# Activations loaded ahead of the weights, a key panel first, and two buffers for the memory tokens

**Profile.** How to read it: one execution, slowest core, us unless ns; L and a number is a source line. 1 busy time by engine, 2 the same in 40 slices (tenths; PEclk the granted TensorE clock), 3 DMA queues, 4 the chain that set the end, 5 groups by cost and what they waited for, 6 DMA issues and landing times.

```text
span 831.2 us, 8689 instructions; the slowest of 8 cores (819.7 to 831.2 us)
## 1 busy us (share of the span) xinstructions
PE 644.5 (78%) x3767; PEld 352.9 (42%) x3767; DVE 227.3 (27%) x316; ACT 155.0 (19%) x236; POOL 96.6 (12%) x71
## 2 busy tenths in 40 slices
PE   3599999799999995999999666666666566666662
PEld 0378778669879972657932111111111111111110
DVE  3833598745542435434210000000000000000002
ACT  3322433134341223134220000000000000000002
POOL 4402134130221405000000000000000000000000
PEclk9699999989998998999979999999999999999998
DMA  8999989996864677899999999999999999999990
GB/s 267 333 300 320 324 274 303 329 228 218 269 219 151 203 213 268 297 337 337 345 333 338 337 347 344 338 341 344 347 332 345 340 345 335 344 343 343 337 329 26
DMA packets 38208, 249.88 MB, mean 301 GB/s; under 512 B 4669, under 2 KB 4813, under 8 KB 10582
## 3 DMA queue, kind: packets, MB, share of 16 engines
q1 hardware_dynamic: 32346, 228.66, 82.2%
q0 software_dynamic: 5536, 20.41, 7.7%
q10 hardware_dynamic: 288, 0.25, 0.1%
HBM read 247.56 MB, written 1.74 MB: 300 GB/s over the span
## 4 chain that ended last, share of the span: by engine, by line
DMA 49%; PE 40%; DVE 7%; ACT 2%; issue 0%; SPq 0%; ACTq 0%; DVEq 0%; POOLq 0%
DMA raw<-weights_dram 44%; PE bank L1104 8%; PE bank L1105 8%; PE bank L1106 8%; PE bank L1074 4%; PE bank L1089 3%; PE bank L1083 3%; DVE xl L874 2%; DMA more_pages<-kc_dram,idx 2%; DMA mem_raw<-mem_fm_dram 1%; DMA x_raw<-x_fm_dram 1%; DVE ml L836 1%; PE bank L1247 1%; DVE s_raw L792 1%; DVE lo L758 1%; DVE x_tok L848 1%
## 5 line engine op out<-in xcount | busy, mean ns | idle before, releaser
L1083 PE MATMUL bank<-raw,xa 128*34 128x512 f32 x704 | 167.8, 603 | 83.0 <-DMA raw<-weights_dram 83.0
L1104 PE MATMUL bank<-xh,whi 128*128 128x258 f32 x448 | 132.9, 297 | 5.1 <-DVE lo L758 5.0
L1106 PE MATMUL bank<-xh,lo 128*128 128x258 f32 x448 | 129.5, 289 | 0.0
L1105 PE MATMUL bank<-xl,whi 128*128 128x258 f32 x448 | 129.4, 289 | 0.0
L1083 PEld LDWEIGHTS bank<-raw,xa 128*34 128x34 f32 x704 | 35.7, 112 | 206.3 <-DMA raw<-weights_dram 143.8
L1089 PE MATMUL bank<-raw,hid_t 128*34 128x512 f32 x352 | 84.1, 599 | 48.6 <-DMA raw<-weights_dram 48.6
L758 DVE TENSOR_TENSOR lo<-raw,whi 128x2048 fp32r<-128x2048 f32 x36 | 83.1, 2308 | 52.1 <-ACT whi L537 51.9
L1104 PEld LDWEIGHTS bank<-xh,whi 128*128 128x128 f32 x448 | 87.9, 196 | 16.0 <-DVE lo L758 8.2
L1105 PEld LDWEIGHTS bank<-xl,whi 128*128 128x128 f32 x448 | 88.1, 197 | 0.1
L1106 PEld LDWEIGHTS bank<-xh,lo 128*128 128x128 f32 x448 | 87.7, 196 | 0.0
L537 ACT ACTIVATE whi<-raw 128x2048 fp32r<-128x2048 f32 x36 | 68.8, 1912 | 68.7 <-DMA raw<-weights_dram 65.0
(11 more groups left out here) (263 smaller groups left out, 571.1 us busy)
## 6 DMA issues: line engine op xcount, KB each, us to landing
raw<-weights_dram SPq DMA_DIRECT2D x212, 1024.0 KB, 31.9
x_raw<-x_fm_dram SPq DMA_DIRECT2D x4, 516.0 KB, 13.9
mem_raw<-mem_fm_dram POOLq DMA_DIRECT2D x2, 1024.0 KB, 9.1
cc<-cc_dram SPq DMA_DIRECT2D x1, 1153.0 KB, 11.3
s<-s_dram SPq DMA_DIRECT2D x1, 512.0 KB, 12.4
o_sts_dram<-s POOLq DMA_DIRECT2D x1, 512.0 KB, 3.3
cmk<-cmk_dram SPq DMA_DIRECT2D x1, 512.0 KB, 8.3
cmv<-cmv_dram SPq DMA_DIRECT2D x1, 512.0 KB, 9.6
```

The costliest lines, as they stand in the source:

```text
L1083: last = mm(out[HALVES[t], :], xa[:, 2 * i + j, :], raw[:, 512 * b:512 * b + 512], start=i == 0 and j == 0, stop=i == 7 and j == 1)
L1104: mm(out, whi[:, hs, cols], th[:, b, 0:n], start=b == 0, stop=False)
L1105: mm(out, whi[:, hs, cols], tl[:, b, 0:n], start=False, stop=False)
L1106: last = mm(out, los[s][:, cols], th[:, b, 0:n], start=False, stop=b == C - 1)
```

**Timings so far.**

| stretch, us | PE busy | VectorE busy | GpSimd busy | granted PE clock | DMA share | GB/s |
|---|---|---|---|---|---|---|
| 10 to 20 | 6.28 | 5.61 | 7.06 | 0.88 | 0.95 | 317 |
| 20 to 30 | 5.59 | 10.00 | 9.61 | 0.61 | 1.00 | 350 |
| 60 to 80 | 20.00 | 8.88 | 5.97 | 1.00 | 1.00 | 317 |
| 140 to 160 | 19.47 | 18.18 | 3.68 | 1.00 | 1.00 | 320 |
| 160 to 180 | 15.48 | 8.43 | 8.55 | 0.83 | 0.97 | 291 |
| 200 to 220 | 20.00 | 8.83 | 3.85 | 1.00 | 0.63 | 204 |
| 320 to 340 | 10.68 | 17.19 | 10.87 | 0.74 | 0.62 | 245 |
| 400 to 600 | 145.70 | 11.78 | 1.27 | 0.97 | 1.00 | 341 |

**Reference program.**

```python
def rmsnorm(x, g):
    xf = x.astype(jnp.float32)
    y = xf * lax.rsqrt(jnp.mean(xf * xf, axis=-1, keepdims=True) + RMS_EPS)
    return (y * g.astype(jnp.float32)).astype(x.dtype)

def mixer_inputs(h, w_in, b_f, w_g2, b_g):
    z = h @ w_in                                       # 2048 -> all of the below
    fq, fk, fv, ff, gq, gk, gv, gr, gg = jnp.split(z, idx, axis=-1)
    fox_logf = jax.nn.log_sigmoid((ff + b_f).astype(jnp.float32))   # 8 columns
    gla_logalpha = jax.nn.log_sigmoid(gg @ w_g2 + b_g) / GLA_TAU    # 16 columns
    ...

def memory_kv(mem, g_mem, w_k, w_v):
    m = rmsnorm(mem, g_mem)
    return (m @ w_k).reshape(B, M, X_HEADS, X_HEAD_DIM), (m @ w_v).reshape(B, M, X_HEADS, X_HEAD_DIM)

xp = xp + mixer_output(o_f, o_g, gr, g_gla_head[l], w_out[l], xp.dtype)
xp = xp + cross_attn(rmsnorm(xp, g_cross[l]), mk, mv, w_xq[l], w_xo[l])
xp = xp + swiglu(rmsnorm(xp, g_ffn[l]), w_ffn_gate[l], w_ffn_up[l], w_ffn_down[l])
```

**Modification.** The activations are loaded ahead of all weights. The item order begins with a key panel and takes one panel and two query items in turn, instead of four query items first. The squares of the prompt and of the memory move from GpSimd to ScalarE, and their sums over feature blocks to TensorE. The narrow projections (24 columns) use the raw activations in 16 unsplit passes ahead of item 0, where there were 48 split passes at item 12. The memory's second half gets its own buffer, so both halves can be loaded ahead. The first two key pages wait for the first item's use instead of the eleventh's; the next two wait for the squares' sum as well.

```diff
-    out = some("qr", 0, 4)
-    for n in range(2):
-        out += [panels[n]] + some("qr", 4 + 2 * n, 6 + 2 * n)
-    out.append(panels[2])
-    for n in range(12):
-        out += [("qr", 8 + n), panels[3 + n]]
+    out = []
+    for n in range(6):
+        out += [panels[n]] + some("qr", 2 * n, 2 * n + 2)
+    out.append(panels[6])
+    for n in range(8):
+        out += [("qr", 12 + n), panels[7 + n]]
...
-KEY_STEPS, VALUE_STEPS = [16 + 14 * j // PAGES for j in range(PAGES)], range(36, 36 + PAGES // 2)
-X_AFTER = (0, 0, 1, 1)
-MEM_STEPS = (OUT0, OUT0 + 1, OUT0 + 4, OUT0 + 5)
+KEY_STEPS, VALUE_STEPS = [17 + 13 * j // PAGES for j in range(PAGES)], range(36, 36 + PAGES // 2)
+MEM_STEPS = (OUT0, OUT0 + 1, OUT0 + 2, OUT0 + 3)
...
-            sp.dma_start(flat(x_own), io["x_own"]).then_inc(S("own_in"), 16)
             x_fm = io["x_fm"].rearrange("p (a b) -> p a b", a=C)
+            for g in range(4):
+                sp.dma_start(x_raw[:, 4 * g:4 * g + 4, :], x_fm[:, 4 * g:4 * g + 4, :]).then_inc(S(f"x_in{g}"), 16)
+                if g == 0:
+                    sp.dma_start(flat(n_raw), io["w_narrow"]).then_inc(S("narrow_in"), 16)
             for w in range(ITEMS):
...
-            for g in range(4):
-                pool.wait_ge(S(f"x_in{g}"), 16)
-                xs, sq = x_raw[:, 4 * g:4 * g + 4, :], x_sq[:, 4 * g:4 * g + 4, :]
-                ch.link(pool.tensor_tensor(sq, xs, xs, ALU.mult))
-                if g:
-                    ch.link(pool.tensor_tensor(x_sq[:, 0:4, :], x_sq[:, 0:4, :], sq, ALU.add))
-            add_blocks(x_sq)
...
-            pool.wait_ge(S("w_used"), 11)
+            pool.wait_ge(S("w_used"), 1)
             for j in range(PAGES):
                 fetch_keys(j)
...
-            for i in range(2):
-                pool.wait_ge(S("mem_used" if i else "vp_used"), i or PAGES // 2)
-                pool.dma_start(mem_raw.rearrange("p a c t -> p (a c t)"), io["mem_fm"][:, ITEM * i:ITEM * (i + 1)]).then_inc(S("mem_in"), 16)
-                ...
-                for q in (2 * i, 2 * i + 1):
-                    ch.link(pool.tensor_tensor(m_sq[:, 4 * q:4 * q + 4, :], mem_blocks(q), mem_blocks(q), ALU.mult))
-                    if q:
-                        ch.link(pool.tensor_tensor(m_sq[:, 0:4, :], m_sq[:, 0:4, :], m_sq[:, 4 * q:4 * q + 4, :], ALU.add))
-            add_blocks(m_sq)
+            for i in (1, 0):
+                pool.wait_ge(S("fox_o" if i else "vp_used"), 1 if i else PAGES // 2)
+                pool.dma_start(flat((mem_more if i else mem_raw).rearrange("p a c t -> p a (c t)")), io["mem_fm"][:, ITEM * i:ITEM * (i + 1)]
+                               ).then_inc(S(f"mem_in{i}"), 16)
...
+            def squares(g):
+                act.activation(x_sq[:, 4 * g:4 * g + 4, :], x_raw[:, 4 * g:4 * g + 4, :], ACT.Square).then_inc(S("x_sq"), 1)
...
+            def narrow(g):
+
+                if g == 0:
+                    pe.wait_ge(S("n_gain"), 1)
+                pe.wait_ge(S(f"x_in{g}"), 16)
+                for t in range(4):
+                    last = mm(bank[3][OWN * t:OWN * t + OWN, 0:T], n_gain[:, 4 * g + t, :], x_raw[:, 4 * g + t, :], start=g == 0, stop=g == 3)
+                if g == 3:
+                    last.then_inc(S("nar_ps"), 1)
+
+            def square_sums(g):
+                if g == 0:
+                    pe.wait_ge(S("head_in"), 16)
+                pe.wait_ge(S("x_sq"), g + 1)
+                for t in range(4):
+                    last = mm(bank[4][OWN * t:OWN * t + OWN, 0:T], ones[:, 0:OWN], x_sq[:, 4 * g + t, :], start=g == 0, stop=g == 3)
+                if g == 3:
+                    last.then_inc(S("sq_ps"), 1)
...
+                if w - 2 in MEM_STEPS:
+                    q = MEM_STEPS.index(w - 2)
+                    pe.wait_ge(S("mem_sq"), q + 1)
+                    pe.wait_ge(S("vt_sb"), 2 * H)
+                    for t in range(4):
+                        last = mm(bank[6][OWN * t:OWN * t + OWN, 256:512], ones[:, 0:OWN], m_sq[:, q % 2, t, :], start=q == 0, stop=q == 3)
+                    last.then_inc(S("msq_ps"), 1)
```

More of the change, by code:

```diff
@@ L46 @@
 RANK = 16
-NARROW = 40
+NARROW = 32
 LEVELS = 5
@@ L88 @@
 OUT0, XQ0, MV0, XO0, GU0, DN0 = POS["out", 0], POS["xq", 0], POS["mv", 0], POS["xo", 0], POS["gu", 0], POS["dn", 0]
-KEY_STEPS, VALUE_STEPS = [16 + 14 * j // PAGES for j in range(PAGES)], range(36, 36 + PAGES // 2)
-X_AFTER = (0, 0, 1, 1)
-MEM_STEPS = (OUT0, OUT0 + 1, OUT0 + 4, OUT0 + 5)
+KEY_STEPS, VALUE_STEPS = [17 + 13 * j // PAGES for j in range(PAGES)], range(36, 36 + PAGES // 2)
+MEM_STEPS = (OUT0, OUT0 + 1, OUT0 + 2, OUT0 + 3)
 STATE_STEPS = [POS["out", 9] + h for h in range(GH)]
-JOINS = {POS["out", 11]: (SLOTS, (("mem_used", 2), ("x_acc", 2))), POS["xq", 0]: (SLOTS + 1, (("st_ps", GH),)),
+JOINS = {POS["out", 11]: (SLOTS, (("x_split", 6), ("mem_sq", 2))), POS["xq", 0]: (SLOTS + 1, (("st_ps", GH),)),
          POS["xq", 1]: (SLOTS + 2, (("st_ps", GH),)), GU0 + 1: (SLOTS + 3, (("states_out", 16 * (1 + GH)), ("gla_own", 1))),
@@ L132 @@
 K_ID, K_ONE, K_LATER, K_PAGES, K_ROW, K_EPS = 0, P, 2 * P, 3 * P, 3 * P + 2 * PAGES, 3 * P + 2 * PAGES + 1
-K_HEAD, K_HALF = K_EPS + 1, K_EPS + 5
-K_ALL = K_HALF + 2
+K_HEAD, K_HALF, K_SUM = K_EPS + 1, K_EPS + 5, K_EPS + 7
+K_ALL = K_SUM + 32 + H
 def shared_constants():
@@ L151, in shared_constants @@
         k[:, K_HEAD + c] = row == 4 * (tile % 2) + c
+    for i in range(RANK + H):
+        k[:, K_SUM + i + (RANK if i >= RANK else 0)] = row == i
     return k
@@ L237, in build @@
     more_pages = tile("more_pages", KV0 + H * T * 4, 2, H * P)
-    m_sq = tile("m_sq", KV0, C, MEM)
+    m_sq, mem_more = tile("m_sq", KV0, 2, C // 4, MEM), tile("mem_more", KV0 + H * T * 4, 2, C // 4, MEM)
     mkT, mv_tok = tile("mkT", KV0, XH, MEM), tile("mv_tok", KV0 + XH * MEM * 4, 2, XH * P)
@@ L266, in build @@
     lev_m = tile("lev_m", G0 + 10560, LEVELS + 1, OWN)
-    n_raw, n_hi, n_lo = (tile(n, G0 + i * 2560, C, NARROW, dt=dt) for i, (n, dt) in enumerate((("n_raw", f32), ("n_hi", f32r), ("n_lo", f32r))))
+    n_raw, n_gain, n_sum = tile("n_raw", G0, C, NARROW), tile("n_gain", G0 + 2048, C, NARROW), tile("n_sum", G0 + 4096, T)
     g_ex = tile("g_ex", G0 + 7680, 2, 512)
@@ L350, in gain @@
             return gains[:, which, b:b + n].rearrange("p (a b) -> p a b", b=1).broadcast_to([P, n, width])
-        HEAD_IN, PARAM_IN = 16 * 2, 16 * 3
-        QR_BANKS = (1, 2, 5, 5, 2)
+        HEAD_IN, PARAM_IN = 16 * 2, 16 * 2
+        QR_BANKS = (5, 2, 5, 5, 2)
         OUT_BANKS, XO_BANKS, DN_BANKS, GU_BANKS, TURN_BANKS = (2, 3), (0, 1), (5, 6), (7, 0), (3, 1)
@@ L390, in mem_blocks @@
         def mem_blocks(q):
-            return mem_raw[:, q % 2]
+            return (mem_raw if q < 2 else mem_more)[:, q % 2]
         @block.sync
@@ L399, in load @@
                 sp.dma_start(raws[slot_of(w)], io["weights"][w]).then_inc(S(arrival(w)[0]), 16)
-            sp.dma_start(flat(x_own), io["x_own"]).then_inc(S("own_in"), 16)
             x_fm = io["x_fm"].rearrange("p (a b) -> p a b", a=C)
+            for g in range(4):
+                sp.dma_start(x_raw[:, 4 * g:4 * g + 4, :], x_fm[:, 4 * g:4 * g + 4, :]).then_inc(S(f"x_in{g}"), 16)
+                if g == 0:
+                    sp.dma_start(flat(n_raw), io["w_narrow"]).then_inc(S("narrow_in"), 16)
             for w in range(ITEMS):
-                for g in range(4):
-                    if w != X_AFTER[g] + 1:
-                        continue
-                    sp.dma_start(x_raw[:, 4 * g:4 * g + 4, :], x_fm[:, 4 * g:4 * g + 4, :]).then_inc(S(f"x_in{g}"), 16)
+                if w == 1:
+                    sp.dma_start(flat(x_own), io["x_own"]).then_inc(S("own_in"), 16)
                 if w == 8:
-                    for dst, src in ((flat(n_raw), "w_narrow"), (small, "small"), (w17, "w17")):
+                    for dst, src in ((small, "small"), (w17, "w17")):
                         sp.dma_start(dst, io[src]).then_inc(S("param_in"), 16)
                 if w == 20:
-                    sp.wait_ge(S("x_acc"), 1)
+                    sp.wait_ge(S("ss_ps"), 1)
                     sp.dma_start(cc, io["cc"]).then_inc(S("cc_in"), 16)
@@ L416, in _ @@
                 if w == POS["out", 14]:
-                    sp.wait_ge(S("x_acc"), 2)
+                    sp.wait_ge(S("x_split"), 8)
+                    sp.wait_ge(S("mem_sq"), 4)
                     sp.dma_start(flat(cmk), io["cmk"]).then_inc(S("cm_in"), 16)
@@ L467, in fetch_keys @@
                     pool.wait_ge(S("x_split"), 4)
-                    pool.wait_ge(S("x_acc"), 1)
+                    pool.wait_ge(S("ss_ps"), 1)
                 pool.indirect_dma_start(key_buffer(j), None, io["kc"], bass.IndirectOffsetOnAxis(ap=idx[:, j:j + 1], axis=0)
@@ L601, in turned_keys @@
                 act.activation(flat(kfT[:, h]), bank[5][:, 256:512], copy).then_inc(S("kfT_sb"), 1)
-            act.dma_start(flat(gains), io["gains"]).then_inc(S("head_in"), 16)
```

(92 more changed lines are left out.)

**Estimate beforehand.** TensorE's order was taken to set the pace up to about 300 us, weight transfers later. Start 10 plus memory stage 8 made 18 us, 830 to 812 us, range 802 to 821; faster by over 0.2% 0.92.

**After the run.** The edit saved 1.4% of the run time.

The kernel now takes 817.64 us (median of 4 runs, 816.13 to 819.38) against 829.44 us before: ratio 0.9862, 95% interval 0.9837 to 0.9887, so 11.8 us less. The profiled execution took 818.52 us, with a span of 816.7 us on its slowest core.

What follows compares the result with a forecast made beforehand.

Steps and rivals of the forecast that it cites:

- the start: Kernel start: first panel 17 us earlier, 7.4 us back, 6 us won, 3 us added; 13 us, counted as 10.
- the memory stage: Memory stage: second load's wait and 7.48 us split go; TensorE idled only 9.8 us, minus 2 for sums: 8 us.
- Both slow splits: VectorE splits, start and memory: slow ones read as GpSimd running beside them; activation split 18.16 us to about 6.5.
- the term of the first panel: Kernel start: with faster split, activations and one panel loaded first, panel 0 starts at 19 us, 17 us earlier.
- The other terms of the start: Start: four query items cost 7.4 us, the narrow product's 16 passes win 6 us, square sums add about 3 us.
- 3 had been allowed: Start: 13 us counted as 10, as DMA is nearly full from 40 to 180 us and four key pages come early.
- The strongest way to slower: Early pages and activations starve panels two and three, memory squares delay output items, last key page later: about 834 us; slower 0.05.
- The failed step: Up to about 300 us TensorE's order sets the pace; microseconds removed before then are DMA idle time and reach the end.

Runs made afterwards that it cites:

- the start alone: The kernel after with its memory stage put back as before (one buffer for both halves, squares on GpSimd): 826.75 us, ratio 0.9950.

**Why the prediction was right in direction and too large.**

The kernel became 11.8 us faster (829.44 to 817.64, ratio 0.9862) where 18 had been forecast, as 10 for the start and 8 for the memory stage. Main cause: TensorE is kept waiting less in two places of the stretch that it paces, by the memory stage (5.6 us with that part alone) and by the start (4.3 us with that part alone). Those two figures, 9.9 us together, are means over the cores at full clock, by which the whole change took 10.2 us. Each gain was there, and each was worth less than forecast.

**Both slow splits came from GpSimd's squares, as forecast.** A split is the VectorE instruction that takes the rounded part off the activations or memory tokens. Without GpSimd's squares, the 16 splits of the activations took 482 ns each instead of 1209, and the last four splits of the memory no longer cost 7.48 us. With the old memory stage put back into the new kernel the 7.48 us returned; with the two loads merely made serial, GpSimd's squares still gone, those splits took 0.48 us each. Busy times of the kernel before by stretch (PE, PEld, DVE, ACT, POOL, granted clock, DMA share, GB/s) show who ran when:

```profile
300.00:308.00 8.00, 8.00 (x57) 5.44 (x54) 4.04 (x10) 3.70 (x10) 0.00 (x0) 0.99 0.95 297
308.00:320.00 12.00, 11.54 (x57) 5.29 (x56) 1.30 (x3) 0.50 (x2) 1.04 (x2) 0.87 0.98 294
320.00:330.00 10.00, 0.68 (x3) 0.68 (x4) 8.76 (x6) 3.97 (x10) 9.60 (x6) 0.74 0.63 263
```

With GpSimd idle (300 to 308 us) a split took about 0.48 us; with GpSimd 9.60 of 10 us busy, about 1.9. The Trainium skill, page "SBUF — State Buffer", section "Who interferes with whom", says that a VectorE instruction with two SBUF inputs contends with a GpSimd instruction that reads SBUF. The traces agree with it by the 482 and 1209 ns above.

**The start: the term of the first panel was mis-sized.** The start of the first panel was put at 19 us, 17 earlier; it came at 22.8, 13.2 earlier. The split of the activations was counted as the last thing to be ready, with the data there at once; but the DMA moved only 188 GB/s in the first 10 us, the activations were in at 14.9 us, and the first panel's weights, queued behind them, at 18.3. Rounding and splitting those took until 22.58 (busy times of the kernel after, in the same order):

```profile
0.00:10.00 10.00, 0.51 (x8) 0.20 (x8) 0.69 (x1) 2.63 (x5) 1.82 (x8) 1.00 0.71 188
10.00:20.00 10.00, 3.84 (x32) 0.61 (x24) 6.72 (x16) 8.16 (x15) 0.91 (x1) 1.00 0.99 335
```

The other terms of the start held: four query items moved behind the first panel (4 x 1.84 us), square sums of 1.88 us plus 0.63, and 6 us saved by the shorter narrow product make 3.9 us; TensorE idled 3.1 us more up to the 15th panel (4.58 against 1.43, mean of the eight cores), where 3 had been allowed. That is 7.0 of the 8.0 us lost between the first and the 15th panel; where the last 1.0 us went was not traced. 5.2 us were left there, and 4.3 at the end with the start alone. No run took the start apart, so what the faster splits, the earlier activations and the new order are each worth is not shown.

**The strongest way to slower was half seen.** The early key pages were feared to starve the second and third panels. They do hold up the fourth, whose weights took 14.79 us to land; with the pages held back to the eleventh item the fifth panel ended 3.4 us earlier. But that moved the pause and made it larger: TensorE's waits from 36 to 200 us rose from 4.6 to 7.2 us, mean of the cores, and the 15th panel came 3.7 us later. The last key page, feared to come later still, was issued at 145.0 us and landed in 13.1, against 146.0 and 17.0 before. The Trainium skill, page "DMA: Bandwidth & Descriptors", section "Issuing engines are not separate DMA queues", says that transfers started by different engines interleave on the same 16 DMA engines. The landing times agree: with pages and weights under way together, weight loads took 14.8 and 21.6 us from issue to landing, and on one core the load for the fourth panel took 11.2 us beside the pages and 5.0 with the pages held back.

**The memory stage: the wait was right, its way to the end was not.** The forecast was 8 us, from 9.8 us of TensorE's idle time less 2 for the new sums; from 280 to 330 us TensorE now waits 0.6 us in all on the slowest core, so the squares on ScalarE hold nothing up there, and the first memory panel came 8.8 us earlier relative to the last prompt panel. The failed step is the sentence that microseconds taken out before 300 us are DMA idle time removed and should reach the end. Between the first and the third memory panel, 4.2 of the 8.8 us were lost again (34.8 us instead of 30.6): an output item takes TensorE 1.84 us, while its 1 MB takes 3.1 us at the 338 GB/s measured from 320 to 340 us; so the wait for the third panel's weights grew from 9.84 us on the slowest core to 14.77. The DMA engines show it: taking out 9.8 us of TensorE's waiting took out only about half as much idle time of theirs. Before, then after, from the last prompt panel to the first memory panel and on to the third, on the slowest cores (columns as above; the last but one is the DMA share):

```profile
298.60:345.40 46.80, 36.70 (x211) 22.44 (x212) 24.68 (x32) 14.00 (x28) 11.91 (x8) 0.85 0.80 269
345.40:375.00 29.60, 29.26 (x175) 16.32 (x175) 8.99 (x13) 8.16 (x14) 2.17 (x4) 1.00 1.00 333
```

```profile
288.90:325.70 36.80, 36.48 (x244) 21.76 (x245) 17.92 (x32) 17.85 (x32) 0.54 (x1) 0.95 0.89 282
325.70:362.00 36.30, 31.04 (x175) 18.12 (x174) 8.96 (x12) 8.14 (x14) 2.18 (x4) 0.91 1.00 342
```

As a mean of the eight cores the DMA engines are busy for 67.5 us of the two stretches in both kernels, and idle for 8.8 us before and 4.3 after, all of it in the first: the 4.5 us less are what the stage won by the third panel (76.3 to 71.7 us). Two runs agree that this is a trade with the weights: the new sums done three times, 3.5 us of added TensorE work, delayed the third panel by 1.7 us, and the two memory loads made serial, 4.2 us of delay, delayed it by 1.8, each with a standard error of 0.8 to 1.0 us. Of the two means, two buffers and no GpSimd squares, each brings the first memory panel forward by about 4.3 us (45.4 to 41.2 without the squares, 41.2 to 36.9 with both buffers in use).

**What stays open.** In the traces of before and after the start's lead grows by 3.0 us between the 15th and the 28th panel. All eight cores of before show a granted TensorE clock of 0.5 (1.2 GHz) for 6.8 us, from 252 to 260 us on, and none of after does; the code there is the same, and in both kernels TensorE's only pause from 200 us to that place is one of 1.2 us. In other runs cores of one kernel differ by the same 3 us (with the two memory loads made serial, six cores took 104.5 us from the 15th to the 28th panel, and two took 107.5). Of the cores of all profiled executions that had kept the full clock up to 200 us but for short spells, 9 of 10 with the old start and 6 of 42 with the new one have the lower clock at that place. So the new start may have made it rarer, which by these shares of 3.0 us would be some 2 us of its 4.3 (an estimate); that this is the change's doing is not shown, and why the clock falls there in one core and not in the next was not tried.

**What to carry to other kernels.**

Work moved off GpSimd can pay through VectorE: look for the same VectorE instruction with two very different mean times, and at what GpSimd does at that moment. When a wait is removed from a stage that one engine paces, follow the lead past the next two or three items: where the next stage eats its input faster than it is loaded, part of the lead turns into a longer wait for weights (here 4.2 of 8.8 us). And a load order that puts more ahead of the first work should be priced with the rate that the trace shows for the first microseconds, not with the later one.

**What was not expected of the hardware.**

The first 10 us of the kernel moved 188 GB/s, the next ten 335, with six large loads already queued at 9 us. Next to nothing moved in the first 2 us (1 GB/s), and 195 and 188 GB/s in the two stretches of 2 us behind them. The lower clock of TensorE near 252 us, with its 3 us, appears at the same place of the work in some cores of a kernel and not in others.
